# Strassen's seven tile products for half the row chunks of three pairs of mixer groups

**Profile.** How to read it: one execution, slowest core, us unless ns; L and a number is a source line. 1 busy time by engine, 2 the same in 40 slices (tenths; PEclk the granted TensorE clock), 3 DMA queues, 4 the chain that set the end, 5 groups by cost and what they waited for, 6 DMA issues and landing times.

```text
span 1657.8 us, 19967 instructions
## 1 busy us (share of the span) xinstructions
PE 1648.4 (99%) x7644; PEld 1372.3 (83%) x7644; DVE 1052.5 (63%) x1336; ACT 776.1 (47%) x991; POOL 172.9 (10%) x219
## 2 busy tenths in 40 slices
PE   9999999999999999999999999999999999999998
PEld 7888888888888888888888888888888888888886
DVE  6558657767566655565575595676765665555645
ACT  7444444444445444454554534444444454444443
POOL 1000118510000000000010001194100000000000
PEclk9999999999999999999999999999999999999999
DMA  9765875876967867777597659668759678678674
GB/s 343 219 196 169 212 214 168 207 191 188 236 178 200 225 206 234 221 201 221 177 277 215 190 161 233 199 176 215 186 181 240 178 205 215 207 226 237 185 228 135
DMA packets 331297, 343.54 MB, mean 207 GB/s; under 512 B 174081, under 2 KB 224513, under 8 KB 330945
## 3 DMA queue, kind: packets, MB, share of 16 engines
q1 hardware_dynamic: 329184, 335.49, 71.4%
q0 software_dynamic: 1728, 6.50, 1.4%
q10 hardware_dynamic: 288, 0.28, 0.1%
HBM read 318.07 MB, written 4.19 MB: 194 GB/s over the span
## 4 chain that ended last, share of the span: by engine, by line
PE 96%; DVE 2%; SPq 1%; DMA 0%; issue 0%; ACT 0%; DVEq 0%; ACTq 0%
PE ps L1608 30%; PE ps L1613 30%; PE ps L1609 30%; PE ps L1656 1%; PE ps L1679 1%; SPq L341 1%; DVE w_lo L978 0%; SPq L403 0%; PE ps L1963 0%; PE ps L1961 0%; PE ps L1962 0%; PE ps L1878 0%; PE ps L1807 0%; PE ps L1692 0%; PE ps L1628 0%; PE ps L1808 0%
## 5 line engine op out<-in xcount | busy, mean ns | idle before, releaser
L978 DVE TENSOR_TENSOR w_lo<-raw,w_hi 128x1024 fp32r<-128x1024 f32 (+1 forms) x577 | 712.4, 1244 | 540.7 <-ACT w_hi L615 539.4
L615 ACT ACTIVATE w_hi<-raw 128x1024 fp32r<-128x1024 f32 (+1 forms) x583 | 612.8, 1055 | 774.3 <-PE ps L1613 701.8
L1608 PE MATMUL ps<-w_hi,lhs 128*128 128x512 f32 (+1 forms) x1988 | 773.6, 389 | 0.0
L1609 PE MATMUL ps<-w_hi,lhs 128*128 128x512 f32 (+1 forms) x1988 | 770.5, 388 | 0.0
L1613 PE MATMUL ps<-w_lo,lhs 128*128 128x512 f32 (+1 forms) x1988 | 528.9, 388 | 0.0
L1608 PEld LDWEIGHTS ps<-w_hi,lhs 128*128 128x128 f32 x1988 | 373.0, 188 | 77.6 <-issue 2.5
L1613 PEld LDWEIGHTS ps<-w_lo,lhs 128*128 128x128 f32 x1988 | 373.1, 188 | 75.2
L1609 PEld LDWEIGHTS ps<-w_hi,lhs 128*128 128x128 f32 x1988 | 373.2, 188 | 74.2
L1609 PE MATMUL ps<-w_hi,yT 128*128 128x512 f32 (+1 forms) x280 | 106.7, 383 | 0.0
L1608 PE MATMUL ps<-w_hi,yT 128*128 128x512 f32 (+1 forms) x280 | 106.6, 383 | 0.0
L1613 PE MATMUL ps<-w_lo,yT 128*128 128x512 f32 (+1 forms) x280 | 72.8, 383 | 0.0
(11 more groups left out here) (198 smaller groups left out, 835.2 us busy)
## 6 DMA issues: line engine op xcount, KB each, us to landing
raw<-in_w_in_dram SPq DMA_DIRECT2D x256, 512.0 KB, 4.7
raw<-in_w_in_dram SPq DMA_DIRECT2D x191, 502.0 KB, 4.4
raw<-in_w_branch_dram SPq DMA_DIRECT2D x64, 512.0 KB, 4.2
raw<-in_w_out_dram SPq DMA_DIRECT2D x64, 512.0 KB, 4.7
proj<-proj SPq DMA_DIRECT2D x160, 32.0 KB, 4.2
raw<-in_b_w_uq_dram SPq DMA_DIRECT2D x6, 512.0 KB, 6.6
wide<-in_x_dram SPq DMA_DIRECT2D x4, 512.0 KB, 8.0
raw<-in_b_w_ukv_dram SPq DMA_DIRECT2D x4, 512.0 KB, 4.6
```

Of the source, the lines that this page charges most:

```text
L615: act.activation(wslot(w_hi, s, n), wslot(raw, s, n), ACT.Copy).then_inc(hi_done, 1)
L978: dve.tensor_tensor(wslot(w_lo, s, n), wslot(raw, s, n), wslot(w_hi, s, n).bitcast(F32), ALU.subtract).then_inc(lo_done, 1)
L1608: pe.matmul(o, hi, wh[:, k], start=first and k == 0, stop=False)
L1609: pe.matmul(o, lo, wh[:, k], start=False, stop=False)
```

**Old kernel.**

- median of 3 runs: 1659.15 us (1658.93 to 1659.42)
- span of the profiled execution: 1657.8 us
- TensorE busy (PE): 1648.4 us, 99%, 7644 matmuls
- VectorE busy (DVE): 1052.5 us, 63%
- ScalarE busy (ACT): 776.1 us, 47%
- GpSimd busy (POOL): 172.9 us, 10%
- chain that ended last: PE 96%, DVE 2%, SPq 1%
- granted TensorE clock: 1.00 in the stretches read below, that is 2.4 GHz

**Computes.**

```
h = rmsnorm(x, pre_g)
pr = split_columns(jnp.einsum('bsd,de->bse', h, w_in))
...    # four mixers on columns of pr: ya, yb, yc, yd
for b, yb_ in enumerate((ya, yb, yc, yd)):
    term = gates[:, :, b] * jnp.einsum('bsw,wd->bsd', yb_, w_branch[b])
    merged = term if merged is None else merged + term
out = rmsnorm(jnp.einsum('bsd,de->bse', merged, w_out), post_g)
return x + out
```

**Patch.** Groups 2 and 3 of layer 0, and groups 4 and 5 of each layer, are worked through as pairs. In a pair, four of the eight row chunks become units: the 2 x 2 tiles of the weights (two row tiles, two column groups) and of the input (two row tiles, two halves of the positions) are multiplied by seven tile products in place of eight (Strassen's scheme in Winograd's form). GpSimd forms four sums of weight tiles per unit, and per layer and unit chunk four sums of input tiles (`left`). ScalarE and VectorE split these sums into high and low parts as they split weights; of a unit's second chunk only one row tile is split. Products that belong to several outputs collect in banks 4 to 7 and are added to banks 0 to 3 at the pair's end (`partials`, `pair_drain`), after which ScalarE scales the result in SBUF (`scaled`). A unit's raw slots are loaded anew only when its sums are made. The pairs fill all eight banks, so a pair begins only when every earlier group has been drained. The order of chunks in a pair is `PAIR`, as (group of the pair, row chunk).

```diff
+FORMED = 4
+PAIR = [(0, 4), (0, 0), (1, 0), (1, 4), (0, 1), (1, 1), (0, 5), (0, 2), (1, 2), (1, 5), (0, 3), (1, 3), (0, 6), (0, 7), (1, 6), (1, 7)]
+PAIR_UNITS = [i for i, (h, c) in enumerate(PAIR) if h == 0 and c < FORMED]
+MIX_PAIRS = [(2, 4), (4,)]
+UNITS = [[g * CPG + i for g in pairs for i in PAIR_UNITS] for pairs in MIX_PAIRS]
...
+                if j >= SLOTS and unit_of(l, j - SLOTS) is not None:
+                    sp.wait_ge(form_made, 2 * unit_number(l, unit_of(l, j - SLOTS)) + 2)
...
+                def left(c):
+                    n = l * FORMED + c
+                    first, second = lhs[:, 0, KC * c:KC * c + 2], lhs[:, 1, KC * c:KC * c + 2]
+                    if n > 0:
+                        pool.wait_ge(left_lo, n)
+                    h = left_sum.rearrange("p (k t) s -> p k t s", k=2)
+                    link(pool.tensor_tensor(left_sum.rearrange("p f s -> p (f s)"), first.rearrange("p k s -> p (k s)").bitcast(F32),
+                                            second.rearrange("p k s -> p (k s)").bitcast(F32), ALU.add))
+                    pool.tensor_tensor(left_raw[:, 1], h[:, 0, 0], h[:, 0, 1], ALU.subtract)
+                    link(pool.tensor_tensor(left_raw[:, 0], h[:, 0, 1], h[:, 1, 1], ALU.add))
+                    link(pool.tensor_tensor(left_raw[:, 2], left_raw[:, 0], h[:, 0, 0], ALU.subtract))
+                    link(pool.tensor_tensor(left_raw[:, 3], h[:, 1, 0], left_raw[:, 2], ALU.subtract))
+                    pool.sem_inc(left_made, 1)
+                def forms(j):
+                    u, n = unit_number(l, j), w_shape(j)[1]
+                    (b11, b21), (b12, b22) = ([wslot(raw, slot_of(l, i), (KC, n))[:, k] for k in range(KC)] for i in (j, j + 1))
+                    for i in (j, j + 1):
+                        pool.wait_ge(raw_loaded[slot_of(l, i)], (l * CHUNKS + i) // SLOTS * 16 + 16)
+                    if u > 0:
+                        pool.wait_ge(form_lo, 2 * u - 1)
+                    t = form_raw[:, :, 0:n]
+                    link(pool.tensor_tensor(t[:, 0], b12, b11, ALU.subtract))
+                    pool.tensor_tensor(t[:, 1], b22, b12, ALU.subtract).then_inc(form_made, 1)
+                    if u > 0:
+                        pool.wait_ge(form_lo, 2 * u)
+                    link(pool.tensor_tensor(t[:, 2], b22, t[:, 0], ALU.subtract))
+                    pool.tensor_tensor(t[:, 3], b21, t[:, 2], ALU.subtract).then_inc(form_made, 1)
+                if l == 0:
+                    pool.wait_ge(first_lhs, 2 * KC)
+                pool.wait_ge(dve_s.sem, dve_s.at(l, "hT3" if l == 0 else "hT7"))
+                for i, j in enumerate(UNITS[l]):
+                    if i == 0:
+                        for c in range(0, 2 if l == 0 else FORMED):
+                            left(c)
+                    forms(j)
+                    if i == 0 and l == 0:
+                        left(2)
+                        left(3)
...
+            def form_split(l, j):
+                u, n = unit_number(l, j), w_shape(j)[1]
+                split(l, j)
+                s = slot_of(l, j + 1)
+                act.wait_ge(raw_loaded[s], (l * CHUNKS + j + 1) // SLOTS * 16 + 16)
+                act.wait_ge(mm_done, l * CHUNKS + j + 2)
+                act.activation(wslot(w_hi, s, (KC, n))[:, 1], wslot(raw, s, (KC, n))[:, 1], ACT.Copy).then_inc(hi_done, 1)
+                for i in range(2):
+                    act.wait_ge(form_made, 2 * u + i + 1)
+                    if u > 1 and i == 0:
+                        a, b = ALL_UNITS[u - 2]
+                        act.wait_ge(mm_done, a * CHUNKS + b + 2 + SLOTS)
+                    act.activation(form_his[u % 2][:, 2 * i:2 * i + 2, 0:n], form_raw[:, 2 * i:2 * i + 2, 0:n], ACT.Copy).then_inc(form_hi, 1)
...
+            def left_split(l, c):
+                act.wait_ge(left_made, l * FORMED + c + 1)
+                act.activation(left_forms[:, c, 0], left_raw, ACT.Copy).then_inc(left_hi, 1)
+            def first_partial(l, a):
+                act.wait_ge(mm_done, l * CHUNKS + a * CPG + PAIR_UNITS[-1] + 2 + SLOTS)
+                act.activation(partial[:, 0, 0:MW], bank(4, 0, MW), ACT.Copy).then_inc(*act_s.did(f"e{a}"))
+            def scaled(l, q):
+                act.wait_ge(dve_drained, l * DRAINS + q + 1 + PAIRS)
+                for t in range(TT):
+                    c = proj[:, t, q * MW:(q + 1) * MW]
+                    last = act.activation(c, c, ACT.Copy, scale=rn[:, t:t + 1])
+                last.then_inc(act_drained, 1)
...
+                    for c in range(FORMED):
+                        left_split(l, c)
                     for g in range(4):
                         splits(l, 28 + 2 * g, 30 + 2 * g)
                         drain(l, g, proj[:, 0, g * MW:(g + 1) * MW], group_end(l, g), rn[:, 0:1])
                     splits(l, 36, 40)
-                for g in range(1, 5 if l == 0 else 1):
...
+                    splits(l, j, j + 1)
+                    left_split(l, 0)
+                    left_split(l, 1)
+                    drain(l, 1, proj[:, 0, MW:2 * MW], j - 1, rn[:, 0:1])
+                    splits(l, j + 1, j + 4)
+                    left_split(l, 2)
+                    left_split(l, 3)
+                    splits(l, j + 4, j + 15)
+                    first_partial(l, 2)
+                    splits(l, j + 15, j + 17)
+                    scaled(l, 2)
+                    splits(l, j + 17, j + 19)
+                    scaled(l, 3)
+                    splits(l, j + 19, j + 24)
...
+                    if g == 6:
+                        splits(l, j, j + 2)
+                        scaled(l, 4)
+                        splits(l, j + 2, j + 4)
+                        scaled(l, 5)
+                    else:
+                        splits(l, j, j + 4)
+                        drain(l, g - 1, col(g - 1), j - 1, rn_of_tile)
...
+            def partials(l, a):
+                e, u3, u4, u7 = (partial[:, i, 0:MW] for i in range(4))
+                dve.wait_ge(act_s.sem, act_s.at(l, f"e{a}"))
+                link(dve.tensor_tensor(u3, bank(5, 0, MW), e, ALU.add))
+                dve.tensor_tensor(u4, bank(7, 0, MW), u3, ALU.add)
+                link(dve.tensor_tensor(u3, bank(6, 0, MW), u3, ALU.add))
+                dve.tensor_tensor(u7, bank(7, 0, MW), u3, ALU.add).then_inc(*dve_s.did(f"Y{a}"))
+            def pair_drain(l, a, h):
+                q, end = a + h, max(i for i, (k, _) in enumerate(PAIR) if k == h)
+                dve.wait_ge(mm_done, l * CHUNKS + a * CPG + end + 1 + SLOTS)
+                dve.wait_ge(dve_s.sem, dve_s.at(l, f"Y{a}"))
+                for t in range(TT):
+                    last = dve.tensor_tensor(proj[:, t, q * MW:(q + 1) * MW], bank(2 * h + t, 0, MW),
+                                             partial[:, (0, 2)[h] if t == 0 else (1, 3)[h], 0:MW], ALU.add)
+                last.then_inc(dve_drained, 1)
...
+                partials(l, 4)
                 j = 6 * CPG
                 splits(l, j, j + 1)
+                pair_drain(l, 4, 0)
...
+            def unit(l, j, c, fresh, last):
+                u, n = unit_number(l, j), w_shape(j)[1]
+                s, z = slot_of(l, j), slot_of(l, j + 1)
+                b11, b21, b22 = (((wslot(w_hi, v, (KC, n))[:, k], wslot(w_lo, v, (KC, n))[:, k])) for v, k in ((s, 0), (s, 1), (z, 1)))
+                t1, t3, t2, t4 = ((form_his[u % 2][:, i, 0:n], form_los[u % 2][i // 2][:, i % 2, 0:n]) for i in range(4))
+                a11, a12, a22 = ([lhs[:, i, KC * c + k, t * P:(t + 1) * P] for i in range(2)] for k, t in ((0, 0), (1, 0), (1, 1)))
+                s1, s3, s2, s4 = ([left_forms[:, c, i, f] for i in range(2)] for f in range(4))
+                def product(b, left, right):
+                    pe.matmul(bank(b, 0, n), left[0], right[0], start=fresh and b > 1, stop=False)
+                    pe.matmul(bank(b, 0, n), left[1], right[0], start=False, stop=False)
+                    return pe.matmul(bank(b, 0, n), left[0], right[1], start=False, stop=last and b > 3)
+                pe.wait_ge(hi_done, l * CHUNKS + j + 1)
+                lo_seen(pe, l, j)
+                product(4, a11, b11)
+                product(0, a12, b21)
+                pe.wait_ge(hi_done, l * CHUNKS + j + 2)
+                lo_seen(pe, l, j + 1)
+                pe.wait_ge(left_lo, l * FORMED + c + 1)
+                product(2, s4, b22)
+                pe.wait_ge(form_lo, 2 * u + 1)
+                product(7, s1, t1)
+                product(6, s3, t3)
+                pe.wait_ge(form_lo, 2 * u + 2)
+                product(5, s2, t2).then_inc(mm_done, 1)
+                product(1, a22, t4).then_inc(mm_done, 1)
+            def pair(l, a):
+                for i, (h, c) in enumerate(PAIR):
+                    j = a * CPG + i
+                    if i in PAIR_UNITS:
+                        unit(l, j, c, i == PAIR_UNITS[0], i == PAIR_UNITS[-1])
+                    elif unit_of(l, j) is None:
```

(80 more changed lines are left out.)

41 lines of the change are left out of this document (28 added, 13 removed).

**After the run.** The kernel now needs 3.6% more time.

The changed kernel takes 1719.18 us (median of 4, 1718.58 to 1721.94) against 1659.29 us on the same chip: the ratio is 1.0364, with a 95% interval of 1.035 to 1.0379. It is slower by 59.9 us; 1668.5 us was forecast, and the range ended at 1677. The profiled execution's span is 1717.7 us.

What follows compares the result with a forecast made beforehand. TensorE sets the time, busy 20.00 of 20 us among input-projection groups. Matmuls saved -7.9, drains +6.7, loss in layer 0's pair 2 +6.5, layer 1's left-hand sums +4: +9.3 us, so 1668.5 us, range 1660 to 1677.

Steps and rivals of the forecast that it cites:

- The gain: TensorE, all 12 units: 21 matmuls in place of 24 each, 36 x 0.219 = 7.9 us removed, all on the path.
- The drains at the starts of pairs: TensorE waits before pair 2 (0.85 us), layer 0's pair 4 (2.8 us) and layer 1's pair 4 (3.0 us): 6.7 us.
- The weight sums: GpSimd's four sums of 502 columns take about 4.7 us per unit; loss of 6.5 us put in layer 0's pair 2.
- a step of 9.4 us against 7.2 us of matmuls: Per unit: GpSimd's sums, then the 4.4 us load into raw slots held until then, against 33 matmuls on TensorE.
- a lead that covers pair 4: Pair 4: what lead there is covers it, so only layer 0's pair 2 was charged, with 6.5 us.
- The input sums in layer 1: Layer 1: four left-hand sums, some 4 us each, run in series and stop ScalarE's splits: 4 us more.
- The strongest way to another end: Not slower: GpSimd keeps ahead, only drains are paid, 1658.0 us; chances given were faster 0.06, within 0.2% 0.14.

Runs made afterwards that it cites:

- the last kernel with a pair of three units in each layer: Two pairs of three units, with VectorE draining group 3 ahead of the first unit's sums and GpSimd starting layer 0's input sums after the norm: 1664.82 us.

**Why the prediction was wrong.**

The direction was right (slower, at 0.80), the size was not: 9.3 us were forecast and 59.9 us measured. The main cause of the loss is that the sums on GpSimd stand on TensorE's path. With the sums of weight tiles and their splits left out the kernel took 1679.5 us in place of 1719.2, with the sums of input tiles left out 1697.7 us, and with both left out, all products and drains in place, 1667.2 us: 52 of the 59.9 us are theirs. Each of these edits takes the sums away together with their splits on ScalarE and VectorE, so the runs alone do not say whose work it is. The trace points to GpSimd: ScalarE stood idle for 38.4 us ahead of its splits of weight sums, waiting for them to be made.

Point by point:

- **The gain, 36 matmuls at 0.219 us, 7.9 us.** Right: TensorE ran 7608 matmuls in place of 7644, and with no wait near their starts were 0.223 us apart, which makes it 8.0 us.
- **The drains at the starts of pairs, 0.85 + 2.8 + 3.0 us.** Near enough as prices of their own: without sums these waits were 0.9, 4.0 and 3.1 us, 1.3 us more in all. Wrong in the changed kernel, where they were 4.2, 7.6 and 6.9 us, because on ScalarE and VectorE, which work in order, these drains stand behind splits of sums that GpSimd had not made yet. Putting the drains of pair 4 ahead of the sums' splits took 7.6 down to 4.9 and 6.9 down to 0.9 us, but only 4.6 us off the time, since 2 us of waits ahead of the sums and 4 us of slow spells came in their place.
- **The weight sums, 4.7 us per unit, a step of 9.4 us against 7.2 us of matmuls, and a lead that covers pair 4; 6.5 us in all.** This is the step that failed, in its price and in its lead. (The 4.7 us of sums and 4.4 us of load that it names add up to 9.1 us, not 9.4.) The price was taken from a GpSimd subtraction with no thought of what VectorE did beside it. Measured, a unit's four sums took 7.0 us, 1.7 us each where 1.2 was forecast. Left alone a sum takes 1.25 us; beside VectorE's splits up to 2.24. Additions put into the kernel before, which nothing waited for, took 2.0 us and made VectorE's split 1.78 us in place of 1.21, with no change of the time. The Trainium skill, "SBUF — State Buffer", section "Who interferes with whom", says that a VectorE instruction with two SBUF inputs contends with a GpSimd instruction that reads SBUF; both traces agree. With 7.0 us of sums and 4.5 us of load a step is 11.5 us against 7.2 us of matmuls; where a unit's sums waited only for the load, they began 10.3 to 12.4 us behind those of the unit before. And there was no lead: GpSimd had waited 10.7 us for raw weights when it began the first sum of layer 0's pair 4, at 108.4 us, and at 112.4 us TensorE already stood waiting for that pair. In the kernel with the input sums left out, the waits inside pair 2 came to 8.5 us, not far from the 6.5 that were forecast for that pair. The two pairs 4 (groups 4 and 5 of either layer), for which nothing but drains had been counted, had 10.1 and 10.8 us, where without any sums they had 4.0 and 3.1. With their slow spells the weight sums cost 39.6 us (30.5 us where the input sums were out already), not 6.5.
- **The input sums in layer 1, 4 us, and between the units of pair 2.** Their mechanism was right (four in series, ScalarE's splits standing behind them), the size was not: 7.0 us of wait in layer 1, 7.4 us ahead of the second unit and most of 4.2 us at pair 2's start; without them the kernel took 21.5 us less (12.3 us less where the weight sums were out already).
- **The clock.** It was not in the sum at all. Behind each of the five waits of over 4 us some ten matmuls ran 0.42 us apart, with a granted clock of 0.50 while they lasted. One wait of 5.19 us put into the kernel before cost 7.5 us: its length and 2.3 us more. That makes about 12 us here. The Trainium skill, "TensorE: Matmul & The Clock Gate", section "Part 1: The HAM clock gate", says that idle time brings the engine to half rate and activity releases it; the traces agree.
- **The strongest way to another end, GpSimd keeping ahead and only drains being paid, 1658.0 us.** The run without any sums is that case, and it took 1667.2 us: its waits were 1.3 us over the forecast, and in its traced execution, the slowest, 3 us of slow spells and some 10 us of longer matmul spacing behind them came on top. So even that end was put too low.

Settled by runs is which sums cost what, the mutual slowing, and the price of one wait. How the 39.6 us divide between the higher price and the missing lead is not settled: no run changes one without the other. Filling the long waits with matmuls of zeros gave 3.3 us of the 12 us only, because new slow spells came behind later waits; the clock's share is thus what the records show and not what could be won back.

**What to carry to other kernels.**

On an engine that is busy 99% of the time a saving of a few microseconds is worth only what survives its waits: one wait of 5.2 us cost 7.5 us here, nearly as much as all 36 saved matmuls brought. Price a helper engine's step beside the engines that it will run with, not alone (1.25 us became 1.7 on average), and close the loop: if a load waits for the step and the step for the load, set their sum (here 7.0 + 4.5 us) against the work between two steps (7.2 us), and ask from when on a lead can be built. In-order engines pass a late sum on to everything behind it, drains included; and three units two chunks apart had no wait over 1.8 us inside their pairs, where the changed kernel's four, one chunk apart, had up to 7.4 (up to 3.3 with the input sums left out).

**What the runs showed of the hardware that was not expected.**

- After a wait TensorE can settle at a longer spacing while the granted clock reads 1.00: 0.233 us from start to start in place of 0.223, 87 matmuls of 502 columns in 20 us in place of 91. It lasted some 100 us in the kernel without sums, behind waits of 4.0 and 3.1 us (about 10 us together), and some 85 us in the last kernel with a pair of three units in each layer, behind one of 1.8 us (about 4 us). Shorter stretches of it stand in other kernels, such as 40 us behind a wait of 10.1 us where the input sums were made earlier, and 5 us in the changed kernel itself. It did not follow the wait of 5.19 us put into the kernel before. What sets it off stays open; the times of the kernels in which it was seen spread by 3 to 8 us from one execution to the next, where the kernel before mostly stays within 1 us.
- Tiny VectorE instructions can take long beside GpSimd's work: in the changed kernel two VectorE operations on 128x1 elements together took 2.53 us (37.77 to 40.30 us) while GpSimd's first addition of 512 columns ran (38.83 to 40.14 us); the two that follow a little later took 0.51 us, and the same pair in the kernel before takes 0.35 us. That the addition held them up is read from this overlap; no run tests it.
- Waits of under 4 us can bring a slow spell too: in the run with matmuls of zeros 15 matmuls or so ran at 0.42 us apart behind waits of 0.9 and 1.8 us within 5 us of each other, and in the last kernel with a pair of three units in each layer some ten did behind a single wait of 1.8 us. Length alone does not decide it: waits of 2.8 us in the changed kernel, and one of 3.1 us in the kernel without weight sums, brought no such spell.
